# Last two expert chunks with their gate and up products in one run and their down products interleaved, and GpSimd adding the tiles of the second mean

**Profiler page.** How to read it: one execution, slowest core, us unless ns; L and a number is a source line. 1 busy time by engine, 2 the same in 40 slices (tenths; PEclk the granted TensorE clock), 3 DMA queues, 4 the chain that set the end, 5 groups by cost and what they waited for, 6 DMA issues and landing times.

```text
span 1069.9 us, 14869 instructions
## 1 busy us (share of the span) xinstructions
PE 917.0 (86%) x5708; PEld 544.3 (51%) x5708; DVE 370.4 (35%) x907; ACT 241.7 (23%) x580; POOL 178.0 (17%) x214
## 2 busy tenths in 40 slices
PE   5999999973988888878999998998388899887786
PEld 4665555532555555434555655553255555453354
DVE  0188551264111111113427855225521111121135
ACT  2210464060111111111230035605211111111104
POOL 3200000003222332211020000000323332322100
PEclk9999999995999999999999998999599999999998
DMA  9993270297999999996995306219989999899951
GB/s 317 378 380 126 99 302 14 117 373 301 385 413 414 411 413 412 409 412 252 409 372 193 118 28 274 112 46 374 356 323 412 413 413 412 330 414 411 414 223 59
DMA packets 80900, 321.93 MB, mean 301 GB/s; under 512 B 13359, under 2 KB 25991, under 8 KB 57537
## 3 DMA queue, kind: packets, MB, share of 16 engines
q1 hardware_dynamic: 66016, 295.72, 69.9%
q0 software_dynamic: 14816, 25.29, 6.5%
HBM read 321.46 MB, written 23.59 MB: 322 GB/s over the span
## 4 chain that ended last, share of the span: by engine, by line
PE 61%; SPq 18%; DMA 9%; ACT 5%; DVE 3%; issue 2%; POOL 0%; POOLq 0%; ACTq 0%; DVEq 0%
PE ps L1186 12%; PE ps L925 11%; PE ps L1139 8%; SPq L608 6%; PE ps L1201 6%; SPq L615 5%; SPq L610 5%; DMA ring<-in_w_up 4%; PE ps L928 4%; PE ps L846 3%; PE ps L890 3%; DMA u_rows<-room 2%; PE ps L1194 1%; ACT room L1471 1%; DMA ring<-in_w_mod 1%
## 5 line engine op out<-in xcount | busy, mean ns | idle before, releaser
L1186 PE MATMUL ps<-ring,tail 128*64 128x256 f32 x1536 | 178.4, 383 | 13.5 <-DMA ring<-in_w_up 10.4
L1186 PEld LDWEIGHTS ps<-ring,tail 128*64 128x64 f32 x1536 | 124.9, 138 | 77.3 <-issue 23.1
L1943 DVE TENSOR_TENSOR room<-room,ps 128x128 f32<-128x128 f32 x68 | 19.5, 287 | 361.0 <-ACT room L1506 361.0
L925 PE MATMUL ps<-room,ring 128*128 128x384 f32 x352 | 118.2, 493 | 2.0 <-ACT room L1347 2.0
L750 POOL DMA_INDIRECT y_pairs<-tail,row_idx x58 | 58.2, 1004 | 289.9 <-ACT tail L1531 289.9
L925 PEld LDWEIGHTS ps<-room,ring 128*128 128x128 f32 x352 | 67.5, 193 | 46.0 <-issue 3.5
L1201 PE MATMUL ps<-ring,krow 128*64 128x512 f32 x352 | 85.3, 602 | 2.6 <-DVE krow L1947 1.3
L1186 PE MATMUL ps<-room,tail 128*64 128x256 f32 x640 | 73.1, 380 | 3.6 <-DMA room<-in_w_up 3.6
L1531 ACT ACTIVATE tail<-ps 128x512 f32<-128x512 f32 x58 | 34.6, 597 | 180.8 <-PE ps L1201 180.8
L745 POOL DMA_INDIRECT room<-u_rows,row_idx x66 | 68.0, 1030 | 23.1 <-issue 20.3
L1506 ACT ACTIVATE room<-ps 128x128 f32<-128x128 f32 x68 | 18.8, 277 | 227.0 <-PE ps L1186 227.0
(11 more groups left out here) (285 smaller groups left out, 1071.0 us busy)
## 6 DMA issues: line engine op xcount, KB each, us to landing
ring<-in_w_gate SPq DMA_DIRECT2D x48, 1024.0 KB, 17.6
ring<-in_w_up SPq DMA_DIRECT2D x48, 1024.0 KB, 22.9
ring<-in_w_down SPq DMA_DIRECT2D x48, 1024.0 KB, 24.0
ring<-in_w_mod SPq DMA_DIRECT2D x10, 3072.0 KB, 10.6
room<-in_w_gate SPq DMA_DIRECT2D x20, 1024.0 KB, 16.9
room<-in_w_up SPq DMA_DIRECT2D x20, 1024.0 KB, 20.6
room<-in_w_down SPq DMA_DIRECT2D x20, 1024.0 KB, 21.8
ring<-in_w_in SPq DMA_DIRECT2D x8, 1536.0 KB, 18.5
```

Of the source, the lines that this page charges most:

```text
L925: last = mm(ps[:, bank, 0:T], slot[s][:, k, c:c + P], uT[:, k, :], start=(k == 0), stop=(k == KD - 1))
L1186: last = mm(ps[W * half:W * (half + 1), b, 0:2 * P].rearrange("p (j f) -> p j f", j=2), xc[:, b, k, :], gate_up_w[s][:, :, k, half * P:(ha ...
```

**Old kernel.**

| what | us |
|---|---|
| time, median of three runs | 1075.9 |
| the profiled execution's own time | 1071.58 |
| its span in the profile | 1069.9 |
| TensorE busy in the span | 917.0 (86%) |
| chunk 30's gate and up products begin, layer 0 / layer 1 | 495.95 / 1024.39 |
| its down products begin | 501.88 / 1029.93 |
| late products begin (L1302) | 506.61 / 1034.66 |
| transposes of `yk` begin (L1311) | 511.88 / 1039.93 |
| mean by matrix of ones begins (L1102) | 517.23 / 1045.29 |
| one VectorE copy 128x512 out of PSUM (L1938) | 0.691 |
| eight interleaved down products of an earlier chunk (L1201) | 1.94 |

**Computes.**

```python
def hier_moe(u, p):
    t = u.reshape(-1, D)
    ...
    h = jax.nn.silu(jnp.einsum('nd,edf->nef', t, p['w_gate'])) * jnp.einsum('nd,edf->nef', t, p['w_up'])
    y = jnp.einsum('nef,efd->nd', h * comb[:, :, None].astype(h.dtype), p['w_down'])

def trunk_layer(x, mod, p, lam_init, rope, ctx_kv):
    ...
    u = x * (1 + scale2) + shift2
    x = layer_norm(ALPHA * x + gate2 * hier_moe(u, p), p['ln2_g'], p['ln2_b'])
```

**Patch.** Chunk 30's gate and up products follow chunk 29's directly. Then both hidden tiles are turned, and all sixteen down instructions run in one sequence that alternates between the two chunks. Both chunks' results are copied out together, one column half by ScalarE, the other by VectorE. In the second layer norm GpSimd adds z tiles 0 to 6, and TensorE multiplies this sum and the last tile by ones, instead of all eight tiles.

```diff
+                for m in range(1, KD - 1):
+                    wait(z_ready, l, KD + m + 1)
+                    if m > 1:
+                        wait(z2_sums, l, m - 1)
+                    nc.gpsimd.tensor_tensor(ln_t[:, 0, :], xT[:, 0, :] if m == 1 else ln_t[:, 0, :], xT[:, m, :],
+                                            ALU.add).then_inc(z2_sums.sem, 1)
...
-                        for m in range(KD):
-                            wait(z_ready, l, KD + m + 1)
-                            last = mm(ps[:, 0, 0:T], C["ones"], xT[:, m, :], start=(m == 0), stop=(m == KD - 1))
-                        last.then_inc(norm_sums.sem, 1)
+                        wait(z2_sums, l, KD - 2)
+                        mm(ps[:, 0, 0:T], C["ones"], ln_t[:, 0, :], start=True, stop=False)
+                        wait(z_ready, l, 2 * KD)
+                        mm(ps[:, 0, 0:T], C["ones"], xT[:, KD - 1, :], start=False, stop=True).then_inc(norm_sums.sem, 1)
...
-                def down_stacked(b, c, s, sig):
+                def last_downs():
                     for f in range(2):
                         for half in range(2):
-                            last = mm(ps[W * c:W * (c + 1), 3 + half, :], hT[:, b, f * W:(f + 1) * W],
-                                      down_w[s][:, f, half * 512:(half + 1) * 512],
-                                      start=(f == 0), stop=(f == 1), tile_position=(0, W * c))
-                    last.then_inc(sig.sem, 1)
+                            for i in (PUT, PUT + 1):
+                                c = i - PUT
+                                last = mm(ps[W * c:W * (c + 1), 3 + half, :], hT[:, i % 2, f * W:(f + 1) * W],
+                                          down_w[SLOT_OF[i]][:, f, half * 512:(half + 1) * 512],
+                                          start=(f == 0), stop=(f == 1), tile_position=(0, W * c))
+                                if f == 1 and half == 1:
+                                    last.then_inc(down_done.sem, 1)
...
+                def turn_h(i):
+                    b = i % 2
+                    wait(h_ready, l, i + 1)
+                    wait(hT_ready, l, i - 1)
+                    tr(ps[:, 2 + 5 * b, 0:P], hrow[:, b, :], ident).then_inc(h_turned.sem, 1)
+
+                def last_chunks():
+                    main_gate_up(PUT + 1)
+                    for i in (PUT, PUT + 1):
+                        turn_h(i)
+                    for i in (PUT, PUT + 1):
+                        wait(down_loaded[SLOT_OF[i]], l, SLOT_USE[i])
+                    wait(hT_ready, l, NS)
+                    wait(y_rows, l, PUT)
+                    last_downs()
...
-                    for i in range(first, end):
+                    for i in range(first, min(end, PUT)):
...
                 main_chunks(SPLIT, NS)
+                last_chunks()
...
                     for i in range(first, end):
+                        if i == PUT:
+                            main_silu(i + 1)
+                            wait(down_done, l, NS)
+                            fn(ystack[:, 0:512], ps[:, 3, :], ID).then_inc(y_rows.sem, 1)
+                            break
...
                 main_chunks(SPLIT, NS)
+                wait(down_done, l, NS)
+                v.tensor_copy(ystack[:, 512:D], ps[:, 4, :]).then_inc(y_rows.sem, 1)
```

More of the change, by code:

```diff
@@ L409, in build @@
         z_summed = signal("z_tiles_summed", 1)
+        z2_sums = signal("z_tiles_added_by_pool", KD - 2)
         centred = signal("centred", 2 * KD)
@@ L1249, in main_chunks @@
                     main_gate_up(first)
-                    for i in range(first, end):
+                    for i in range(first, min(end, PUT)):
                         b = i % 2
-                        wait(h_ready, l, i + 1)
-                        wait(hT_ready, l, i - 1)
-                        tr(ps[:, 2 + 5 * b, 0:P], hrow[:, b, :], ident).then_inc(h_turned.sem, 1)
+                        turn_h(i)
                         if i + 2 < end:
@@ L1261, in main_chunks @@
                         wait(hT_ready, l, i + 1)
-                        wait(y_rows, l, i if i >= PUT else i - 1)
+                        wait(y_rows, l, i - 1)
                         if i == 0:
                             wait(late_ready, l, 1)
[L1265 to L1268, removed]
+                        down(b, s, down_done)
                         if i + 1 < end:
@@ L1520, in main_chunks @@
                     for i in range(first, end):
-                        wait(down_done, l, i + 1)
[L1522 to L1531, removed]
+                        if i == PUT:
[3 more added lines that the diff above has]
+                            break
+                        wait(down_done, l, i + 1)
+                        if i in (SPLIT, SPLIT + 1):
+                            act.wait_ge(e_stored[i % 2].sem, (before + (turns + 2 * l + 2)) * 8)
+                            act.nop(nofuse=True)
+                        if l or i >= 2:
+                            wait(y_stored[i % 2], l, i // 2)
+                        fn(yrow[:, i % 2, :], ps[:, 3 + i % 2, :], ID).then_inc(y_rows.sem, 1)
                         if SPLIT <= i < SPLIT + KD:
```

**Estimate beforehand.** Weight landings, then VectorE's routed sums, were taken to bound the chunk tail. Savings of 1.6 us (layer 1), about 2.2 (layer 0) and 0.5 per layer (mean), about 4.8 less some clock loss, gave 1071.6 us, range 1068.3 to 1075.5.

**Effect.** The edit hardly moved the run time (+0.43%).

The changed kernel takes 1078.64 us (median of 20 runs, 1074.28 to 1081.0) against 1073.78 us (20 runs, 1070.78 to 1076.48) before: a ratio of 1.0043, 95% interval 1.0034 to 1.0051, or about 4.9 us more. The forecast was 1071.6 us, 4.3 us under the 1075.9 us that three runs had given before the change. The profiled execution of the changed kernel took 1075.22 us with a span of 1073.6 us (1069.9 before). It is among the faster of its 20 runs; those of 1078 us and more show a mean granted clock of 0.951 to 0.957, the profiled one 0.959, and no trace shows where they lose the rest.

The account below looks back on a forecast made before the run.

Parts of the forecast that it names:

- when the weights land: End of each layer's expert chunks: chunk 30's up weights estimated to land at 1022.4 (layer 1) and 494.0 us (layer 0).
- the price of the products: End of layer 1's expert chunks: chunk 30's gate and up products take 3.67 us on TensorE, ending at 1026.1.
- A lower clock after new idle time: On TensorE after its new idle time: some of the 4.8 us saved would be lost; no size given.
- what ends the tail: Layer 1: VectorE's half copy precedes three routed-sum pairs of 2.03 us; tail ends at 1038.3 instead of 1039.93, 1.6 saved.
- the mean on GpSimd: Second layer norm: six GpSimd adds, 6.3 us, then two products of 0.67; ends 10.1 us in, 0.5 saved per layer.
- The way to a slower kernel that the prediction named: Second layer norm: GpSimd adds of 1.5 us bring the mean 2.9 us later per layer, about 1078; slower chance 0.12.

**Why the prediction was wrong.**

**The main cause of the slowdown** is an idle stretch that the new order opens on TensorE and the clock that it loses there. Chunk 30's gate and up products stand directly behind chunk 29's, but they can begin only 7.45 us (layer 0) and 7.82 us (layer 1) after chunk 29's products began, when their last weights have landed. TensorE waits 3.77 and 4.15 us, its granted clock falls to 0.50, and the 32 products take 6.27 and 6.39 us instead of 3.67. With four useless products put into the wait and nothing else changed, they took 3.67 us again, the clock stayed at 1.00, and the kernel took 1.0010 times the time before (0.9995 to 1.0025) instead of 1.0043 (1.0034 to 1.0051). The Trainium skill, "TensorE: Matmul & The Clock Gate", section "HAM oscillation — how this bites in real kernels", describes a loop in which DMA waits between groups of products throttle the engine, so that each group starts at the lower rate. The trace agrees, with 0.50 in the last microsecond of the wait and 0.52 to 0.54 through the products.

**Step that failed first: when the weights land.** The prediction put chunk 30's up weights 5.8 and 6.1 us after chunk 29's products began: it read a microsecond with a DMA share of 0.13 or 0.23 as the end of the last load and went back 2.6 us for one megabyte. In the changed kernel the products could begin at 7.45 and 7.82 us. The trace of the kernel before shows why the share misled. At the time that was predicted for layer 1, 29 of the 32 landings of chunk 30's gate and up weights had come, and the last three came 1.5 to 1.9 us later; in layer 0 it was 28 of 32, and the last came 1.6 us later. Here the falling share meant that most parts of the load were there, not that the load was. In the old order the products had begun at 7.74 and 8.12 us, 0.3 and 0.05 us behind the last landing, so the new order could gain only 0.3 us of start where 1.9 and 2.0 were counted on. With the wait for those weights taken away (chunk 30 reading chunk 29's weights) the transposes of `yk` came 1.6 and 2.9 us earlier than before the change and the kernel took 0.9978 times the time before (0.9967 to 0.9989): the interleaved order gained only where the weights were there.

**Step that failed next: the price of the products.** They were entered at 3.67 us, the full-clock duration. A lower clock after new idle time was named as a loss without a working; the forecast left about 0.5 us for it in the whole kernel (1075.9 less 4.8 is 1071.1, and 1071.6 was forecast). It was 2.6 to 2.7 us in each layer, larger than any gain counted. At the measured start and 3.67 us the tail would just break even: with the four useless products in the wait the transposes began 23.32 and 23.66 us after chunk 29's products, against 23.67 and 23.66 before. The sum has a slip besides: its terms give layer 0 a gain of 2.0 us, not 2.2.

**Right: what ends the tail.** The prediction had VectorE's half copy push the three routed sums behind it, and those, not the late products, release the transposes. So it was: the transposes wait for VectorE's last sum, 6.0 us after the copy ended (1037.09 + 0.69 to 1043.74), and the late products are through 0.5 us earlier. Both chunks' sixteen down products, interleaved, took 3.65 us (3.8 estimated); one chunk's eight alone had taken 3.62.

**Half right: the mean on GpSimd.** The prediction had six adds on GpSimd and two products take the place of eight products, and end 0.5 us sooner in each layer. The add was estimated at 0.95 us and took 0.99, with starts 1.14 us apart where 1.05 was counted. The Trainium skill, "GPSIMD Engine Reference", section "3.1 Elementwise — side-by-side cycle accounting", gives 4497 ns for an add of 2048 elements; scaled by length to 384, that page's figure makes an estimate of 0.84 us. The trace's 0.99 us is longer, and it decides. The small misses added up: the first add began 2.55 us after the transposes instead of 2.3, the six adds took 6.67 us instead of 6.3, the products 1.56 instead of 1.33. (The prediction's terms add up to 9.9 us, not the 10.1 that it gave.) The mean ended 10.85 us after the transposes began, against 10.7 before, so 0.5 us saved per layer became 0.15 lost, and 1.2 to 1.5 lost where its products ran at about half clock. Alone in the kernel before, this part took 1.0007 times the time (0.9995 to 1.0018).

**The way to a slower kernel that the prediction named**, an add of 1.5 us on GpSimd, is not the one that came true: the adds took 0.99 us.

**What stays open** is the last 0.1%. With useless products in the wait the kernel still took 1.0010 times the time before, and how much of that is the mean on GpSimd is not shown: this interval (0.9995 to 1.0025) and that of the mean alone (0.9995 to 1.0018) both hold no change.

**What to carry to other kernels.**

Before moving products ahead of others, find when their operands are complete: from the wait that ends there, from the last landing of the load, or from a run that removes the wait, but not from a falling average of DMA activity. If that is when they already start, the reorder only trades useful work for idle time. Idle time on TensorE can cost more than its length: here 3.8 to 4.2 us of it made the products behind it 2.6 to 2.7 us longer. Enter what stands behind a new gap at the lower clock's duration too, and keep other products in the gap. Moving sums from a dense TensorE stretch to a slower engine also opens such a gap, here of 3.66 us.

**What the runs showed that was not expected.**

The same gap does not always have the same price. GpSimd's adds leave TensorE idle for 3.66 to 3.67 us in each layer of all four profiled kernels that have them. The mean's products behind the gap ran at full clock in three of the eight cases (0.91 and 0.81 us) and at about half in five (1.46 to 1.65 and 1.48 to 1.49 us). The loss can go on behind the mean: the sixteen products that follow it in layer 0 took 1.92 us where the mean had run at full clock, and 2.26, 2.36 and 3.40 us in the three kernels where it had not.

Shorter gaps differ as well. In the kernel whose chunk 30 read chunk 29's weights, 2.9 us ahead of layer 0's down products held 0.64 us of transposes, and the clock behind it was 0.68; in layer 1, 3.3 us held 0.65 us of transposes, and the clock behind it was 1.00. Why equal gaps differ so is not shown.
